# A last layer norm whose mean step is taken into the weights: down tiles and residual centred on the chip

## The chip, the cores and the metric

The kernel runs on the 8 cores of one Trainium2 chip, the same program on each, with its own share of the rows. The metric is the device time in microseconds of the slowest core, per execution; the median of the runs is what is compared. Nothing is exchanged between cores.

## What is computed

One layer of a decoder over a prompt of 1024 rows and 8 samples of 4 new rows, D = 1024 features, everything in float32. The stage that the change touches is the last line of the layer:

```
x <- LN2(alpha*x + mix)
x <- LN3(alpha*x + 0.5*SwiGLU_2(x))

SwiGLU(x) = (silu(x @ gate) * (x @ up)) @ w_down          w_down: 2816 x 1024
LN(z)     = (z - mean(z)) * rsqrt(mean((z - mean(z))^2) + 1e-5) * g + b     over the 1024 features
```

The mean over the features is linear. If each row of w_down has its own mean taken off, and x its own mean over the features, then alpha*x + 0.5*(...)@w_down has mean zero and LN3 needs no mean of its own.

## The kernel before

Each core owns 132 rows (NQ): 128 of the prompt and 4 of one sample. Activations lie feature-major: 128 partitions by KB = 8 blocks of 132 columns. Ahead of the last stage stand the first feed-forward, the convolution branch, attention, the projections and LN2; nothing of them is changed.

**Weight stream.** One list of tiles of 128 x 1024 floats (512 KB), `STREAM`, fixes the order in which SyncE loads them (`load_tile`) and TensorE uses them. In the last stages they rotate through 11 places (`raw`, `w_ring`): tile n is loaded when tile n−11 has been used (`place_free`, semaphore `w_used`). The last part of the list is f2(0,0), f2(0,1), and then, for j = 0 to 21, the two up tiles f2(j+1,0), f2(j+1,1) and the down tile d2(j).

**The second feed-forward (`ff2_pe`, `ff2_act`, `ff2_dve`).** TensorE makes up(0), then for each of the 22 j's up(j+1) and down(j). up(j) is two `whole_linear` calls (L548 in the profile), each 8 products of a 128x128 block with x2 (the output of LN2), which the profile counts as 16 instructions. ScalarE applies silu to one result (L1989), VectorE multiplies by the other and by 0.5 (L2007, semaphore `h_done`), and down(j) (L1968) adds 8 products into the PSUM banks 4 to 6, where all 22 j's accumulate. down(j) waits for its product and, by `tile_ready`, for its tile.

**LN2 and LN3.** LN2 and LN3 share helpers. `ln_pe` (L568) multiplies by a matrix of 1/1024, which puts the mean in every partition; `ln_dve_centre` (L582) subtracts it; `ln_act_square` (L595), `ln_pe_var` (L575) and `ln_act_rstd` (L599, L601) give the reciprocal deviation. In LN2 VectorE scales the 8 blocks one by one (`ln_dve_scale`, L589), ScalarE adds the bias (`ln_act_shift`, L606, semaphore `x2_done`), and TensorE's first up tile waits for each block of x2. In LN3:

```
for h, half in enumerate(HALVES):
    act.wait_ge(S["ln_scaled"], KB + 2 + h)
    for kb in range(half.start, half.stop):
        act.activation(x1o[:, kb, :], x2[:, kb, :], ACT.Identity, bias=lnp[:, 7, kb:kb + 1],
                       scale=lnp[:, 6, kb:kb + 1]).then_inc(S["ln_aff"], 1)
    act.wait_ge(S["ln_aff"], KB + half.stop)
    act.dma_start(O["y_t"][:, half, :], x1o[:, half, :]).then_inc(S["out_saved"], 16)
```

Ahead of that VectorE forms alpha*x2 + down in three groups of blocks (0 to 2, 3 to 5, 6 and 7; L2016, semaphore `y_sum`), the first two as soon as their banks are done, subtracts the mean and multiplies by the deviation in two halves (L2024). `keep_warm` (L1895) are products whose results nobody reads. L522, L844 and others are the products of earlier stages; L460 is a subtraction on weight tiles that GpSimd and VectorE share there, L1075 are the taps of the convolution, L1567 GpSimd's sums of LN1. In the last two stages GpSimd has nothing to do.

Of the kernel before, what the change touches and what calls it, by code (L numbers as in the profile page):

```python
# [8 lines left out]
ACT = mybir.ActivationFunctionType  # L9
# [6 lines left out]
P = 128  # L16
D = 1024
KB = D // P
# [223 lines left out]
def job_kept(job):  # L242
# [33 lines left out]
    "s_scan", "s_log", "s_a", "s_turned", "s_at", "sv_used", "om_done", "om_sum", "so_out", "so_kept",  # L276
    "az_out", "az_done", "a_capped", "a_e", "a_l", "a_sp", "a_scan", "a_carry", "a_loga", "a_a", "a_turned", "a_at", "a_pair", "a_o",
    "bz_small", "bz_out", "bz_done", "b_capped", "b_e", "b_l", "b_sp", "b_scan", "b_loga", "b_a", "b_turned", "b_at", "b_pair", "b_o",
    "pb_done", "mix_a", "mix_done", "res_done", "x2_done", "g_silu", "h_done", "y_sum", "out_saved",
] + [f"xa_in{k}" for k in range(KB)] \  # L280
    + [f"w_landed{r}" for r in range(PLACES)] + [f"page_in{r}" for r in range(ASLOTS)]

# [5 lines left out]
def build(nc, A, O):  # L288
    with ExitStack() as top:
# [29 lines left out]
        pages_i, rows_i = sb("pages_i", [P, PAGES], I32), sb("rows_i", [P, PAGES], I32)  # L319
        b_rep, vis, carry = sb("b_rep", [P, H]), sb("vis", [P, NB]), sb("carry", [P, H])  # L320
        eps, one = sb("eps", [P, 1]), sb("one", [P, 1])


        with ExitStack() as c:
# [1562 lines left out]
        def far_pool(pool):  # L1887
            lows_to(pool, W_END)

        def keep_warm(pe, times, bank):
# [61 lines left out]
        def ff2_pe(pe):  # L1954
            pe.wait_ge(S["ln_log"], 2)

            def up(j):
                for k, sem in ((0, "g_silu"), (1, "h_done")):
                    if j >= 2:
                        pe.wait_ge(S[sem], j - 1)  # L1960
                    whole_linear(pe, PLACE["f2", j, k], 2 * k + j % 2, x2, "x2_done" if j == 0 and k == 0 else None)

            def down(j):
                n = PLACE["d2", j]
                tile_ready(pe, n)
                pe.wait_ge(S["h_done"], j + 1)
                for d in range(KB):
                    mm = pe.matmul(down_sum(d), whole(n, d * P, (d + 1) * P), hidden_h[:, j % 3, :],  # L1968
                                   start=(j == 0 and d % 3 == 0), stop=(j == FT - 1), skip_group_check=True)
                    if j == FT - 1 and d in (2, 5):  # L1970
                        mm.then_inc(S["down_out"], 1)
                mm.then_inc(S["w_used"], 1)

            up(0)
            for j in range(FT):
                if j + 1 < FT:
                    up(j + 1)
                down(j)
            keep_warm(pe, 2, 0)
            ln_pe(pe, 2, x2, 0, "y_sum", [1] * 3 + [2] * 3 + [3] * 2)  # L1980
            keep_warm(pe, 1, 1)
            ln_pe_var(pe, 2, 1, lsq)

        def ff2_act(act):
            for j in range(FT):
                act.wait_ge(S["w_used"], used("f2", j, 0))
                if j >= 2:
                    act.wait_ge(S["h_done"], j - 1)
                act.activation(gated_h[:, j % 2, :], ps[:, j % 2, 0:NQ], ACT.Silu).then_inc(S["g_silu"], 1)  # L1989
            nc.scalar.preload_act_table_set("natural_log_exp_and_others")  # L1990
            ln_act_square(act, 2, x2, lsq)
            ln_act_rstd(act, 2, 1, tlog[:, 0, :], tlog[:, 1, :])
            for h, half in enumerate(HALVES):
                act.wait_ge(S["ln_scaled"], KB + 2 + h)
                for kb in range(half.start, half.stop):
                    act.activation(x1o[:, kb, :], x2[:, kb, :], ACT.Identity, bias=lnp[:, 7, kb:kb + 1],
                                   scale=lnp[:, 6, kb:kb + 1]).then_inc(S["ln_aff"], 1)
                act.wait_ge(S["ln_aff"], KB + half.stop)
                act.dma_start(O["y_t"][:, half, :], x1o[:, half, :]).then_inc(S["out_saved"], 16)

        def ff2_dve(dve):
            for j in range(FT):
                dve.wait_ge(S["w_used"], used("f2", j, 1))
                dve.wait_ge(S["g_silu"], j + 1)
                if j >= 3:
                    dve.wait_ge(S["w_used"], used("d2", j - 3))
                dve.scalar_tensor_tensor(out=hidden_h[:, j % 3, :], in0=gated_h[:, j % 2, :], scalar=0.5,  # L2007
                                         in1=ps[:, 2 + j % 2, 0:NQ], op0=ALU.mult, op1=ALU.mult).then_inc(S["h_done"], 1)
            dve.wait_ge(S["x2_done"], KB)
            for n, some in enumerate((slice(0, 3), slice(3, 6), slice(6, KB))):  # L2010
                if n < 2:
                    dve.wait_ge(S["down_out"], (KB - 1) * (2 * FG - 1) + 2 * KB + n)
                else:
                    dve.wait_ge(S["w_used"], W_END)
                width = (some.stop - some.start) * NQ
                dve.scalar_tensor_tensor(out=x2[:, some, :], in0=x2[:, some, :], scalar=ALPHA,  # L2016
                                         in1=ps[:, 4 + n, 0:width].rearrange("p (d n) -> p d n", n=NQ),
                                         op0=ALU.mult, op1=ALU.add).then_inc(S["y_sum"], 1)
            dve.wait_ge(S["y_sum"], 3)
            ln_dve_centre(dve, 2, x2, 0)  # L2020
            dve.wait_ge(S["ln_rstd"], 3)
            dve.wait_ge(S["ln_sq"], 5)
            for h, half in enumerate(HALVES):
                dve.tensor_tensor(x2[:, half, :], x2[:, half, :],  # L2024
                                  tlog[:, 1, :].unsqueeze(1).broadcast_to([P, KB // 2, NQ]), ALU.mult).then_inc(S["ln_scaled"], 1)

# [2 lines left out]
        @block.sync  # L2031
        def _(sp):
            for h in range(2):
                for n in range(FIRST):
                    load_half(sp, n, h)
            for kb in range(4, KB):
                sp.dma_start(acc_a[:, kb, :], A["xa_t"][:, kb, :]).then_inc(S[f"xa_in{kb}"], 16)
            load_tile(sp, 2)
            for n in range(3, W_END):
                load_tile(sp, n)  # L2040
                if n == 4:
                    for dst, name in CONSTS:
                        sp.dma_start(dst[:], A[name]).then_inc(S["const_in"], 16)
                if n >= 8 and n % 2 == 0 and n < 8 + 2 * KB:
                    kb = (n - 8) // 2
                    sp.dma_start(acc_b[:, kb, :], A["xb_t"][:, kb, :]).then_inc(S[f"xa_in{kb}"], 16)

            sp.wait_ge(S["tail_saved"], 16 * KB)
            sp.wait_ge(S["out_saved"], 80)

        @block.gpsimd
        def _(pool):
            pool.memset(tma[:, 0, 0:240], 0.0).then_inc(S["consts_set"], 1)
            pool.memset(one[:, :], 1.0).then_inc(S["consts_set"], 1)
            pool.memset(eps[:, :], EPS).then_inc(S["consts_set"], 1)
            lna_pool(pool)
            ffb_pool(pool)
            gap_pool(pool)
            far_pool(pool)

        @block.tensor
        def _(pe):
# [143 lines left out]
```

## Time and profile before

| | us |
|---|---|
| median of 3 runs | 1313.83 (1313.16 to 1314.36) |
| profiled execution, its own time | 1313.87 |
| its span, slowest core (5) | 1311.8 |
| spans of the 8 cores | 1308.7 to 1311.8 |

| engine | busy, core 5 |
|---|---|
| TensorE | 1291.0 (98%) |
| VectorE | 621.8 (47%) |
| ScalarE | 487.9 (37%) |
| GpSimd | 329.1 (25%) |

The profile is of one execution. Its span runs from the first to the last instruction of a core; the time of the execution is some 2 us longer. A busy share is a mean over stages of different kinds, so the places of the change are read by stretch: the chain that ended last gives, in order of time, what released what; the timeline gives the start and length of an instruction and how long its engine had been idle; groups by form give mean lengths in nanoseconds.

### The profile page before, as it was taken

The page shows a single profiled execution, that of the slowest core. Times are in us where ns is not written, and L with a number is a line of the kernel's source. Part 1 is how long each engine was busy: PE and PEld are TensorE (multiplying, and loading weights), DVE is VectorE, ACT ScalarE, POOL GpSimd, SP SyncE. Part 2 cuts the span into 40 slices and gives each one's busy share as a digit, 9 for nine tenths or more (in the row PEclk, how much of TensorE's full clock was granted, in tenths as well). Part 3 has the DMA queues.
Part 4 walks back from the last instruction along what each step waited for, and adds up shares of the span by engine and source line. Part 5 has one row for each costly group of instructions (what it writes and reads, how often), then busy time and mean ns, then how long its engine had stood idle before and what let it go on. Part 6 is the DMA issues. An engine that isn't in the chain of part 4 may idle for free.

```text
span 1311.7 us, 21833 instructions; the slowest of 8 cores (1308.7 to 1311.8 us)
## 1 busy us (share of the span) xinstructions
PE 1291.0 (98%) x9123; PEld 1253.4 (96%) x9123; DVE 621.8 (47%) x1064; ACT 487.9 (37%) x714; POOL 329.1 (25%) x169
## 2 busy tenths in 40 slices
PE   8999999999999999999999999999999999999997
PEld 7999999999999999999999988998998999999997
DVE  3323222223676785867841421468667866320001
ACT  5333442223553442534423322347436555210002
POOL 2655655557102010020134524222240000000000
PEclk9999999999999999999999999999999999999999
DMA  6654344341354352433565314112131211578991
GB/s 190 199 158 125 114 130 128 112 129 65 113 148 128 117 162 82 165 124 125 159 154 157 123 49 145 65 65 65 49 124 43 76 50 64 177 257 264 299 293 44
DMA packets 52345, 171.75 MB, mean 131 GB/s; under 512 B 7956, under 2 KB 10644, under 8 KB 52248
## 3 DMA queue, kind: packets, MB, share of 16 engines
q1 hardware_dynamic: 46304, 158.02, 38.8%
q0 software_dynamic: 2304, 8.39, 2.0%
q10 hardware_dynamic: 3640, 3.96, 1.4%
q8 instruction: 72, 1.18, 0.4%
q14 instruction: 25, 0.20, 0.0%
HBM read 167.92 MB, written 2.42 MB: 130 GB/s over the span
## 4 chain that ended last, share of the span: by engine, by line
PE 92%; DVE 3%; ACT 1%; DMA 1%; issue 1%; SPq 1%; POOL 0%; DVEq 0%; ACTq 0%
PE ps L522 38%; PE ps L844 11%; PE ps L548 9%; PE ps L649 7%; PE ps L535 4%; PE ps L1709 4%; PE ps L990 3%; PE ps L1700 3%; PE ps L1968 3%; PE ps L537 2%; PE ps L1504 1%; DMA acc_a<-in_xa_t 1%; PE ps L1771 1%; PE ps L1755 1%; PE ps L1226 1%
## 5 line engine op out<-in xcount | busy, mean ns | idle before, releaser
L460 POOL TENSOR_TENSOR wl<-raw,wh 128x1024 fp32r<-128x1024 f32 x117 | 282.3, 2425 | 587.7 <-ACT wh L455 587.4
L455 ACT CAST wh<-raw 128x1024 fp32r<-128x1024 f32 x202 | 208.4, 1045 | 344.7 <-PE ps L522 122.3
L522 PE MATMUL ps<-xb,wh 128*128 128x320 f32 x1408 | 266.0, 310 | 0.0
L522 PEld LDWEIGHTS ps<-xb,wh 128*128 128x128 f32 x1408 | 220.4, 188 | 4.6 <-issue 4.0
L522 PE MATMUL ps<-xa,wh 128*128 128x388 f32 x800 | 206.9, 340 | 0.3 <-POOL wl L460 0.3
L522 PE MATMUL ps<-xb,wl 128*128 128x320 f32 x704 | 160.4, 309 | 0.0
L522 PEld LDWEIGHTS ps<-xa,wh 128*128 128x128 f32 x800 | 145.9, 188 | 0.6 <-issue 0.6
L522 PE MATMUL ps<-xa,wl 128*128 128x388 f32 x400 | 135.9, 340 | 0.0
L460 DVE TENSOR_TENSOR wl<-raw,wh 128x1024 fp32r<-128x1024 f32 x85 | 103.2, 1223 | 39.3 <-ACT wh L455 39.1
L522 PEld LDWEIGHTS ps<-xb,wl 128*128 128x128 f32 x704 | 117.9, 188 | 0.0
L921 DVE TENSOR_TENSOR acc_b<-acc_b,ps 128x640 f32<-128x640 f32 x80 | 65.6, 821 | 98.2 <-PE ps L844 98.2
L844 PE MATMUL ps<-ghb,wh 128*128 128x320 f32 x320 | 99.4, 311 | 0.5 <-DVE acc_b L921 0.5
L844 PE MATMUL ps<-ghb,wl 128*128 128x320 f32 x320 | 98.8, 309 | 0.0
L844 PE MATMUL ps<-glb,wh 128*128 128x320 f32 x320 | 98.8, 309 | 0.0
L1075 DVE SCALAR_TENSOR_TENSOR taps<-glu,wdw,taps 128x162 f32<-128x162 f32 x224 | 83.6, 449 | 0.0
L716 DVE SCALAR_TENSOR_TENSOR tma<-tma,ps 128x388 f32<-128x388 f32 x22 | 12.3, 558 | 145.5 <-PE ps L522 136.8
L535 PE MATMUL ps<-xa,wh 128*128 128x264 f32 (+1 forms) x320 | 79.2, 338 | 0.0
L522 PEld LDWEIGHTS ps<-xa,wl 128*128 128x128 f32 x400 | 75.1, 188 | 0.0
L537 PE MATMUL ps<-xa,wl 128*128 128x132 f32 (+1 forms) x320 | 73.7, 230 | 0.0
L697 DVE TENSOR_TENSOR acc_a<-acc_a,ps 128x388 f32<-128x388 f32 x88 | 48.1, 557 | 30.9 <-PE ps L649 30.9
L844 PEld LDWEIGHTS ps<-ghb,wh 128*128 128x128 f32 x320 | 60.2, 188 | 2.0 <-issue 1.0
L902 DVE SCALAR_TENSOR_TENSOR tmb<-tmb,ps 128x640 f32<-128x640 f32 x22 | 18.1, 821 | 92.5 <-PE ps L522 92.4
(253 smaller groups left out, 2283.8 us busy)
## 6 DMA issues: line engine op xcount, KB each, us to landing
raw<-in_w_tiles SPq DMA_DIRECT2D x226, 512.0 KB, 4.4
w_ring<-in_w_tiles SPq DMA_DIRECT2D x66, 512.0 KB, 5.4
acc_b<-in_xb_t SPq DMA_DIRECT2D x8, 320.0 KB, 4.8
raw<-in_w_tiles SPq DMA_DIRECT2D x4, 256.0 KB, 7.9
acc_a<-in_xa_t ACTq DMA_DIRECT2D x4, 194.0 KB, 8.1
acc_a<-in_xa_t SPq DMA_DIRECT2D x4, 194.0 KB, 9.8
x_scratch<-cy ACTq DMA_DIRECT2D x1, 528.0 KB, 3.2
out_k_t<-ka ACTq DMA_DIRECT2D x1, 528.0 KB
```

Source lines behind the costliest of these rows:

```text
L455: act.copy(high(n), place(PLACE_OF[n])).then_inc(S["w_high"], 1)
L460: eng.tensor_tensor(low(n), place(PLACE_OF[n]), high(n).bitcast(F32), ALU.subtract) \
L522: mm = pe.matmul(out, w(n, kb * P, (kb + 1) * P), x[:, part, kb, cols], start=(kb == 0 and k == 0), stop=(kb == KB - 1 and k == 2))
L535: pe.matmul(out.rearrange("p (h n) -> p h n", h=2), high(n, kb * P, (kb + 1) * P), both, start=(kb == 0), stop=False, skip_group_check=True)
L537: mm = pe.matmul(out[:, 0:width], low(n, kb * P, (kb + 1) * P), both[:, 0, :], start=False, stop=(kb == KB - 1), skip_group_check=True)
L548: mm = pe.matmul(ps[:, bank, 0:NQ], whole(n, kb * P, (kb + 1) * P), x[:, kb, :], start=(kb == 0), stop=(kb == KB - 1), skip_group_check=True)
L649: mm = pe.matmul(ps[:, 4 + d % 4, 0:TA], w(n + k, d * P, (d + 1) * P), x[:, 2 * (g % 2) + k, :], start=(k == 0 and i == 0), stop=(k == 1 a ...
L697: dve.tensor_tensor(acc_a[:, d, :], acc_a[:, d, :], ps[:, 4 + d % 4, 0:TA], ALU.add) \
L844: mm = pe.matmul(ps[:, 2 * (d % 2) + c, 0:CH], w(n + k, d * P, (d + 1) * P), x[:, (2 * g + k) % 3, BOTH[c]], start=(k == 0 and i == 0), st ...
L921: dve.tensor_tensor(duo(acc_b[:, d, :]), duo(acc_b[:, d, :]), pset(d % 2), ALU.add) \
L1075: dve.scalar_tensor_tensor(out=dst, in0=src, scalar=wdw[:, i, j:j + 1], in1=dst, op0=ALU.mult, op1=ALU.add).then_inc(S["tap_done"], 1)
L1709: mm = pe.matmul(ps[:, bank, 0:2 * P], xb[:, x, kb, part * P:(part + 1) * P], w(tile, off, off + 2 * P), start=(kb == 0 and k == 0), stop= ...
```

## The change

1. VectorE centres each down tile in place, once it has landed (`centre_tile`): the sum of each row, that by 1/1024, and the subtraction of this column from the tile. It does tile 0 ahead of all and tile j+1 right after product j. down(j) waits for the tile's centring (`d2_cent`) in place of its landing.
2. GpSimd adds the 8 blocks of x2 up (`ff2_pool`); behind down(2) TensorE makes the mean of that in bank 7, and behind product 5 and tile 6 VectorE writes x2 less the mean into x1o. The up tiles go on reading x2.
3. alpha*x1o + down then has mean zero. Mean products, centring and the keep-warm products of LN3 are gone. ScalarE squares the three groups as they come, TensorE starts on each in turn.
4. The last step: ScalarE makes blocks 0 to 3 and stores them, as before; blocks 4 to 7 are VectorE's (TENSOR_SCALAR with two column operands), and SyncE stores them.

New semaphores (x2_sum, x2_mean, x2_cent, d2_sum, d2_mean, d2_cent, y_aff) and two tiles of 128 x 2 (row_sum, row_mean) are declared; the rest of the diff:

```diff
pages_i, rows_i = sb("pages_i", [P, PAGES], I32), sb("rows_i", [P, PAGES], I32)
         b_rep, vis, carry = sb("b_rep", [P, H]), sb("vis", [P, NB]), sb("carry", [P, H])
         eps, one = sb("eps", [P, 1]), sb("one", [P, 1])
+        row_sum, row_mean = sb("row_sum", [P, 2]), sb("row_mean", [P, 2])
 
 
         with ExitStack() as c:
...
         def far_pool(pool):
             lows_to(pool, W_END)
 
+        def ff2_pool(pool):
+            for kb in range(1, KB):
+                pool.wait_ge(S["x2_done"], kb + 1)
+                if kb > 1:
+                    pool.wait_ge(S["x2_sum"], kb - 1)
+                pool.tensor_tensor(mixr[:, 0, :], x2[:, 0, :] if kb == 1 else mixr[:, 0, :], x2[:, kb, :], ALU.add) \
+                    .then_inc(S["x2_sum"], 1)
+
 
 
         def keep_warm(pe, times, bank):
...
 
             def down(j):
                 n = PLACE["d2", j]
-                tile_ready(pe, n)
+                pe.wait_ge(S["d2_cent"], j + 1)
                 pe.wait_ge(S["h_done"], j + 1)
                 for d in range(KB):
                     mm = pe.matmul(down_sum(d), whole(n, d * P, (d + 1) * P), hidden_h[:, j % 3, :],
...
                 if j + 1 < FT:
                     up(j + 1)
                 down(j)
-            keep_warm(pe, 2, 0)
-            ln_pe(pe, 2, x2, 0, "y_sum", [1] * 3 + [2] * 3 + [3] * 2)
-            keep_warm(pe, 1, 1)
-            ln_pe_var(pe, 2, 1, lsq)
+                if j == 2:
+                    pe.wait_ge(S["x2_sum"], KB - 1)
+                    pe.matmul(ps[:, 7, 0:NQ], avg[:, :], mixr[:, 0, :], start=True, stop=True).then_inc(S["x2_mean"], 1)
+            for kb in range(KB):
+                if kb % 3 == 0:
+                    pe.wait_ge(S["ln_sq"], 4 + kb // 3)
+                mm = pe.matmul(ps[:, 1, 0:NQ], avg[:, :], lsq[:, kb, :], start=(kb == 0), stop=(kb == KB - 1))
+            mm.then_inc(S["ln_var"], 1)
 
         def ff2_act(act):
             for j in range(FT):
...
                     act.wait_ge(S["h_done"], j - 1)
                 act.activation(gated_h[:, j % 2, :], ps[:, j % 2, 0:NQ], ACT.Silu).then_inc(S["g_silu"], 1)
             nc.scalar.preload_act_table_set("natural_log_exp_and_others")
-            ln_act_square(act, 2, x2, lsq)
+            for n, some in enumerate(THIRDS):
+                act.wait_ge(S["y_sum"], n + 1)
+                act.activation(lsq[:, some, :], x1o[:, some, :], ACT.Square).then_inc(S["ln_sq"], 1)
             ln_act_rstd(act, 2, 1, tlog[:, 0, :], tlog[:, 1, :])
-            for h, half in enumerate(HALVES):
-                act.wait_ge(S["ln_scaled"], KB + 2 + h)
-                for kb in range(half.start, half.stop):
-                    act.activation(x1o[:, kb, :], x2[:, kb, :], ACT.Identity, bias=lnp[:, 7, kb:kb + 1],
-                                   scale=lnp[:, 6, kb:kb + 1]).then_inc(S["ln_aff"], 1)
-                act.wait_ge(S["ln_aff"], KB + half.stop)
-                act.dma_start(O["y_t"][:, half, :], x1o[:, half, :]).then_inc(S["out_saved"], 16)
+            act.wait_ge(S["ln_scaled"], KB + 2)
+            for kb in range(KB // 2):
+                act.activation(x2[:, kb, :], x1o[:, kb, :], ACT.Identity, bias=lnp[:, 7, kb:kb + 1],
+                               scale=lnp[:, 6, kb:kb + 1]).then_inc(S["ln_aff"], 1)
+            act.wait_ge(S["ln_aff"], KB + KB // 2)
+            act.dma_start(O["y_t"][:, HALVES[0], :], x2[:, HALVES[0], :]).then_inc(S["out_saved"], 16)
+
+        THIRDS = (slice(0, 3), slice(3, 6), slice(6, KB))
 
         def ff2_dve(dve):
+
+            def centre_tile(j):
+                n = PLACE["d2", j]
+                landed(dve, n)
+                total, mean = row_sum[:, j % 2:j % 2 + 1], row_mean[:, j % 2:j % 2 + 1]
+                dve.tensor_reduce(total, whole(n, 0, D), mybir.AxisListType.X, ALU.add).then_inc(S["d2_sum"], 1)
+                dve.wait_ge(S["d2_sum"], j + 1)
+                dve.tensor_scalar(mean, total, 1.0 / D, None, ALU.mult).then_inc(S["d2_mean"], 1)
+                dve.wait_ge(S["d2_mean"], j + 1)
+                dve.tensor_scalar(whole(n, 0, D), whole(n, 0, D), mean, None, ALU.subtract).then_inc(S["d2_cent"], 1)
+
+            centre_tile(0)
             for j in range(FT):
                 dve.wait_ge(S["w_used"], used("f2", j, 1))
                 dve.wait_ge(S["g_silu"], j + 1)
...
                     dve.wait_ge(S["w_used"], used("d2", j - 3))
                 dve.scalar_tensor_tensor(out=hidden_h[:, j % 3, :], in0=gated_h[:, j % 2, :], scalar=0.5,
                                          in1=ps[:, 2 + j % 2, 0:NQ], op0=ALU.mult, op1=ALU.mult).then_inc(S["h_done"], 1)
-            dve.wait_ge(S["x2_done"], KB)
-            for n, some in enumerate((slice(0, 3), slice(3, 6), slice(6, KB))):
+                if j + 1 < FT:
+                    centre_tile(j + 1)
+                if j == 5:
+                    dve.wait_ge(S["x2_done"], KB)
+                    dve.wait_ge(S["x2_mean"], 1)
+                    for half in HALVES:
+                        dve.tensor_tensor(x1o[:, half, :], x2[:, half, :],
+                                          ps[:, 7, 0:NQ].unsqueeze(1).broadcast_to([P, KB // 2, NQ]),
+                                          ALU.subtract).then_inc(S["x2_cent"], 1)
+            dve.wait_ge(S["x2_cent"], 2)
+            for n, some in enumerate(THIRDS):
                 if n < 2:
                     dve.wait_ge(S["down_out"], (KB - 1) * (2 * FG - 1) + 2 * KB + n)
                 else:
                     dve.wait_ge(S["w_used"], W_END)
                 width = (some.stop - some.start) * NQ
-                dve.scalar_tensor_tensor(out=x2[:, some, :], in0=x2[:, some, :], scalar=ALPHA,
+                dve.scalar_tensor_tensor(out=x1o[:, some, :], in0=x1o[:, some, :], scalar=ALPHA,
                                          in1=ps[:, 4 + n, 0:width].rearrange("p (d n) -> p d n", n=NQ),
                                          op0=ALU.mult, op1=ALU.add).then_inc(S["y_sum"], 1)
             dve.wait_ge(S["y_sum"], 3)
-            ln_dve_centre(dve, 2, x2, 0)
             dve.wait_ge(S["ln_rstd"], 3)
-            dve.wait_ge(S["ln_sq"], 5)
-            for h, half in enumerate(HALVES):
-                dve.tensor_tensor(x2[:, half, :], x2[:, half, :],
+            dve.wait_ge(S["ln_sq"], 6)
+            for half in HALVES:
+                dve.tensor_tensor(x1o[:, half, :], x1o[:, half, :],
                                   tlog[:, 1, :].unsqueeze(1).broadcast_to([P, KB // 2, NQ]), ALU.mult).then_inc(S["ln_scaled"], 1)
+            dve.wait_ge(S["ln_scaled"], KB + 3)
+            for kb in range(KB // 2, KB):
+                dve.tensor_scalar(x2[:, kb, :], x1o[:, kb, :], lnp[:, 6, kb:kb + 1], lnp[:, 7, kb:kb + 1],
+                                  ALU.mult, ALU.add).then_inc(S["y_aff"], 1)
 
 
 
...
                     kb = (n - 8) // 2
                     sp.dma_start(acc_b[:, kb, :], A["xb_t"][:, kb, :]).then_inc(S[f"xa_in{kb}"], 16)
 
+            sp.wait_ge(S["y_aff"], KB // 2)
+            sp.dma_start(O["y_t"][:, HALVES[1], :], x2[:, HALVES[1], :]).then_inc(S["out_saved"], 16)
             sp.wait_ge(S["tail_saved"], 16 * KB)
             sp.wait_ge(S["out_saved"], 80)
 
...
             ffb_pool(pool)
             gap_pool(pool)
             far_pool(pool)
+            ff2_pool(pool)
 
         @block.tensor
         def _(pe):
```

How it stands in the program, VectorE first, the end of the second feed-forward and LN3. Before (hidden_h is the product, ps the PSUM banks, x is x2):

```order
L2007 SCALAR_TENSOR_TENSOR hidden_h<-gated_h,ps 128x132 [waits w_used,g_silu] x19
L2016 SCALAR_TENSOR_TENSOR x<-x,ps 128x396 [waits down_out,x2_done]
L2016 SCALAR_TENSOR_TENSOR x<-x,ps 128x396 [waits down_out]
L2016 SCALAR_TENSOR_TENSOR x<-x,ps 128x264 [waits w_used]
L582 TENSOR_TENSOR x<-x,ps 128x528 [waits ln_mean,y_sum]
L582 TENSOR_TENSOR x<-x,ps 128x528
L2024 TENSOR_TENSOR x<-x,tlog 128x528 [waits ln_sq,ln_rstd]
L2024 TENSOR_TENSOR x<-x,tlog 128x528
```

The same place now, from the last but one tile on:

```order
L2036 SCALAR_TENSOR_TENSOR hidden_h<-gated_h,ps 128x132 [waits w_used,g_silu]
L2024 TENSOR_REDUCE row_sum<-w_ring 128x1 [waits w_landed9]
L2026 TENSOR_SCALAR row_mean<-row_sum 128x1 [waits d2_sum]
L2028 TENSOR_SCALAR w_ring<-w_ring,row_mean 128x1024 [waits d2_mean]
L2036 SCALAR_TENSOR_TENSOR hidden_h<-gated_h,ps 128x132 [waits w_used,g_silu]
L2054 SCALAR_TENSOR_TENSOR x1o<-x1o,ps 128x396 [waits down_out,x2_cent]
L2054 SCALAR_TENSOR_TENSOR x1o<-x1o,ps 128x396 [waits down_out]
L2054 SCALAR_TENSOR_TENSOR x1o<-x1o,ps 128x264 [waits w_used]
L2061 TENSOR_TENSOR x1o<-x1o,tlog 128x528 [waits ln_sq,ln_rstd,y_sum]
L2061 TENSOR_TENSOR x1o<-x1o,tlog 128x528
L2065 TENSOR_SCALAR x<-x1o,lnp 128x132 [waits ln_scaled]
L2065 TENSOR_SCALAR x<-x1o,lnp 128x132 x3
```

Three instructions have come between two products, the two subtractions of the mean are gone, and four of the eight affine steps have come behind the scaling.

TensorE at the end of the program, before:

```order
L1968 MATMUL ps<-hidden_h,w_ring 128x132 [waits h_done,w_landed9]
L1968 MATMUL ps<-hidden_h,w_ring 128x132 x7
L1895 MATMUL ps<-wdw,avg 128x240 x2
L568 MATMUL ps<-x,avg 128x132 [waits y_sum] x8
L1895 MATMUL ps<-wdw,avg 128x240
L575 MATMUL ps<-lsq,avg 128x132 [waits ln_sq]
L575 MATMUL ps<-lsq,avg 128x132 x3
L575 MATMUL ps<-lsq,avg 128x132 [waits ln_sq]
L575 MATMUL ps<-lsq,avg 128x132 x3
```

and now:

```order
L1978 MATMUL ps<-hidden_h,w_ring 128x132 [waits h_done,d2_cent]
L1978 MATMUL ps<-hidden_h,w_ring 128x132 x7
L1995 MATMUL ps<-lsq,avg 128x132 [waits ln_sq]
L1995 MATMUL ps<-lsq,avg 128x132 x2
L1995 MATMUL ps<-lsq,avg 128x132 [waits ln_sq]
L1995 MATMUL ps<-lsq,avg 128x132 x2
L1995 MATMUL ps<-lsq,avg 128x132 [waits ln_sq]
L1995 MATMUL ps<-lsq,avg 128x132
```

The variance products (of lsq, the squares) follow the last down product directly, in three groups; the down product waits for the centring in place of the landing.

## Rows read from the trace of the kernel before

**Rows 1.** The cores: span and mean granted TensorE clock
```profile
core 5: 1311.8 us, clock 0.997
```

**Rows 2.** The chain that ended last, two down tiles: start us, us, what
```profile
1283.29 1.80 PE ps L1968 x16
1288.69 1.80 PE ps L1968 x16
```

**Rows 3.** The same chain, from the last down tile on
```profile
1294.09 3.60 PE ps L1968 x32
...
1298.50 1.81 PE ps L568 x16
...
1301.84 2.08 PE ps L575 x16
...
1305.44 1.67 ACT x1o L1996 x4
...
1307.13 0.34 ACTq L1999
```

**Rows 4.** Timeline from 1285 us: start, us, engine line op out<-in [idle before <-releaser]
```profile
1294.13 0.29 DVE L2007 SCALAR_TENSOR_TENSOR hidden_h<-gated_h,ps 128x132 f32<-128x132 f32 x1 [5.11 <-PE ps L548]
...
1296.67 1.51 DVE L2016 SCALAR_TENSOR_TENSOR x<-x,ps 128x396 f32<-128x396 f32 x3 [2.25 <-PE ps L1968]
...
1304.69 1.33 DVE L2024 TENSOR_TENSOR x<-x,tlog 128x528 f32<-128x528 f32 x2 [2.96 <-ACT tlog L601]
...
1309.21 0.34 ACTq L1999 DMA_DIRECT2D out_y_t<-x1o  x1
```

**Rows 5.** What the DMA moved from 1285 to 1312 us, 40 slices of 0.675 us
```profile
GB/s 0 0 24 0 0 0 0 0 0 0 0 0 12 0 0 0 0 0 0 0 0 0 0 0 0 0 0 0 0 0 0 0 0 3 372 25 0 344 56 0
```

**Rows 6.** Groups by form: line engine op shapes xcount | busy, mean ns | idle
```profile
L2016 DVE SCALAR_TENSOR_TENSOR x<-x,ps 128x396 f32<-128x396 f32 x2 | 1.1, 567 | 2.3 <-PE ps L1968 2.3
...
L595 ACT ACTIVATE lsq<-x 128x528 f32<-128x528 f32 x2 | 1.3, 642 | 7.2 <-DVE x L582 7.2
...
L1989 ACT ACTIVATE gated_h<-ps 128x132 f32<-128x132 f32 x22 | 6.2, 280 | 105.0 <-PE ps L548 105.0
...
L555 DVE TENSOR_REDUCE own<-ps 128x132 f32<-128x264 f32 x24 | 10.2, 426 | 2.9 <-PE ps L537 2.9
...
L1847 DVE TENSOR_SCALAR eb<-zb 128x640 f32<-128x640 f32 x16 | 7.1, 483 | 0.0
...
L1072 DVE TENSOR_SCALAR taps<-glu,wdw 128x162 f32<-128x162 f32 x8 | 2.4, 298 | 0.0
...
L1451 DVE COPY carry<-ea 128x1 f32<-128x1 f32 x16 | 2.5, 154 | 0.6
...
L1069 DVE TENSOR_SCALAR taps<-glu,wdw,bdw 128x162 f32<-128x162 f32 x8 | 2.9, 365 | 0.3
```

**Rows 7.** Timeline at the start of the second feed-forward
```profile
1177.29 2.22 DVE L589 SCALAR_TENSOR_TENSOR x1o<-x1o,lnp,tlog 128x132 f32<-128x132 f32 x8 [2.97 <-ACT tlog L601]
...
1177.68 2.47 ACT L606 ACTIVATE x<-x1o,lnp 128x132 f32<-128x132 f32 x8 [0.42 <-DVE x1o L589]
...
1178.22 7.87 PE L548 MATMUL ps<-x,w_ring 128*128 128x132 f32 x64
```

**Rows 8.** GpSimd beside VectorE: timelines from 404 us, line L1075, two groups
```profile
404.30 4.83 POOL L460 TENSOR_TENSOR wl<-raw,wh 128x1024 fp32r<-128x1024 f32 x2 [66.45 <-ACT wh L455]
...
405.41 5.69 DVE L1075 SCALAR_TENSOR_TENSOR taps<-glu,wdw,taps 128x162 f32<-128x162 f32 x8
...
L1075 DVE SCALAR_TENSOR_TENSOR taps<-glu,wdw,taps x224: 370/380/2575, 368.1 to 680.9; 128x162 f32<-128x162 f32 x112
...
L1567 POOL TENSOR_TENSOR tmb<-tmb,acc_b 128x320 f32<-128x320 f32 x12 | 10.5, 873 | 1.7
...
L460 POOL TENSOR_TENSOR wl<-raw,wh 128x1024 fp32r<-128x1024 f32 x117 | 282.4, 2426 | 587.7 <-ACT wh L455 587.3
```

**Rows 9.** SyncE's loads, 1200 to 1300 us: time to landing
```profile
DMA to landing us min/median/max: 5.0/5.8/7.1
```

More of the change, by code:

```diff
@@ L278 @@
     "bz_small", "bz_out", "bz_done", "b_capped", "b_e", "b_l", "b_sp", "b_scan", "b_loga", "b_a", "b_turned", "b_at", "b_pair", "b_o",
-    "pb_done", "mix_a", "mix_done", "res_done", "x2_done", "g_silu", "h_done", "y_sum", "out_saved",
+    "pb_done", "mix_a", "mix_done", "res_done", "x2_done", "x2_sum", "x2_mean", "x2_cent",
+    "d2_sum", "d2_mean", "d2_cent", "g_silu", "h_done", "y_sum", "y_aff", "out_saved",
 ] + [f"xa_in{k}" for k in range(KB)] \
```

## The prediction

> **What bounds the kernel now.** I read the cores first: core 5 is the slowest, 1311.8 us, at a granted clock of 0.997 [rows 1]. All other rows are core 5's. Then the chain that ended last. Until the last down product it is one gapless string of matmuls: in the second feed-forward a step is two up tiles and one down tile, from 1283.29 to 1288.69, so 5.40 us, 1.80 of it the down tile and 3.60 the up tiles [rows 2]. There TensorE alone decides. From 1297.69 (1294.09 + 3.60) on, the chain is a relay: mean products, centring, squares, variance products, logarithm and exponential, scaling, affine step, store [rows 3]. From 1297.69 to the end at 1311.76 are 14.1 us, in which every hand-over counts. The change touches both regimes: it shortens the relay, and it gives VectorE and GpSimd work beside the string.
>
> **What it removes: the mean step.** Before, the variance products begin at 1301.84 [rows 3]. In the changed kernel they need only squares of sums. The three sums (L2016) run from 1296.67 for 1.51 us [rows 4], the first of 396 columns taking 0.57 [rows 6], so it is there at 1297.24. Its square: 528 columns take 0.642 and 132 columns 0.280 on ScalarE [rows 6], in between 0.52 for 396, with 0.03 of hand-over done at 1297.79. The second sum is there at 1297.79, its square at 1298.34; the third, at 1298.18, has its square of 264 columns (0.40) at 1298.77. TensorE starts at 1297.84 and takes 2.08 us for its 16 matmuls [rows 3]; groups two and three would be reached at 1298.5 and 1299.2, when their squares are ready. It ends at 1299.92 instead of 1303.92: **4.00 us off**. The keep-warm products that went were between those matmuls and cost nothing of their own now.
>
> **What it splits: the last step.** From the end of the variance to the first scaling stays 0.77 us (1303.92 to 1304.69), so scaling begins at 1300.69, and ScalarE's four affine steps at 1301.44, done by 1303.11 (1.67), store at 1303.13 [rows 3]. VectorE finishes both halves of the scaling at 1302.02 (1.33) [rows 4] and then makes four of its own. A TENSOR_SCALAR with two column operands took 0.365 for 162 columns [rows 6]; at 132 I take 0.35, the next one starting 0.27 later as in the eight of L589 [rows 7]: 1.15, store issued by SyncE near 1303.27. Before, the last store was issued at 1309.21 [rows 4]: 5.94 us earlier. But before, the two stores were 2.08 us apart and now they are 0.13 apart. The GB/s row shows each as a burst of its own, the first at 372 GB/s [rows 5]; 264 KB at that rate are 0.73 us. If the second queues behind the first, the end is 0.73 after the lone case; the time from the last issue to the end was 2.55 (1311.76 − 1309.21), so 1303.14 + 2.55 + 0.73 = 1306.42: **5.34 us saved**. Bounds: 5.94 with no queueing, 5.1 if VectorE's steps run slow.
>
> **What it adds on TensorE.** One matmul pair for the residual's mean: 1.81/8 [rows 3] = **+0.23 us**, in the string. It waits for GpSimd's seven sums, due by 1184 against the place of that product after the third down tile, near 1198.7: nothing.
>
> **What it adds on VectorE: 22 tile centrings.** The sum over 1024 columns: TENSOR_REDUCE takes 0.426 for 264 and a one-column copy 0.154 [rows 6], so 1.03 ns a column and 1.21 in all. The mean 0.15. The subtraction, in place: 640 columns with a constant took 0.483, which with 0.154 fixed is 0.51 ns a column, and 162 with one column operand took 0.298, 0.06 over that line [rows 6]. The ends for 1024 are 0.68 and the sum's 1.21; I take 0.74, nearest to these rows. With hand-overs 2.2 us a tile, 48 in all, at zero on the path: VectorE idles 5.11 of the 5.40 of a step [rows 4]. Is the tile there? Eleven places rotate; the place of down tile j comes free after the first up tile of step j−2, 7.5 us before VectorE's turn (after product j−1). Loads land 5.0 to 7.1 us after issue [rows 9]. Late landing would first be borne by 3.9 us until product j is due, and TensorE asks for tile and product another 5.1 us on. If this cover were gone, each step would pay. The residual's centring (two of 0.7) is beside step 5: 4.2 us with the rest, under 5.40. The last tile (VectorE from 1289.0) is ready by 1291.2, its use is at 1295.9.
>
> **What it adds on GpSimd, and what that costs.** The seven sums of x2 start as soon as two blocks of x2 are there, while VectorE still scales for LN2 (eight L589 from 1177.29, 2.22 in all) and ScalarE and TensorE follow block by block [rows 7]. VectorE instructions with two SBUF inputs do not run beside GpSimd's here: two GpSimd subtractions hold 404.30 to 409.13, and eight taps that start at 405.41 need 5.69 us, where eight at the usual 0.38 are 3.0; the longest of their kind took 2.575 [rows 8]. GpSimd adds of 320 and 1024 columns took 0.873 and 2.426 [rows 8], so 132 columns about 0.46. The first add can start near 1178.4, with blocks 5, 6 and 7 still to be scaled. An add gets in ahead of one, two or all three: 0.46 to 1.38, of which ScalarE's trail swallows some 0.2 (it ends 0.64 after VectorE, 1180.15 against 1179.51, and at least 2.47/8 = 0.31 of that is its own last block). **I take +0.6**, two adds, between 0 and 1.2. The first up tile waits for each block, so it goes straight into the string. The Trainium skill (SBUF — State Buffer, "SBUF: two separate sides") makes the pair of ports that VectorE and GpSimd share an exclusive lock held for a whole instruction. By that rule and no other traffic the toll would be the 1.2, and without it 0; the taps' rows are on its side.
>
> **Sum.** −5.34 + 0.23 + 0.6 = **−4.5 us**. The profiled execution took 1313.87, its span 1311.8; that gives 1309.4, and the median of the runs (1313.83) is 0.04 below that execution, so it carries over. A measurement of this kernel tells about 0.2% (2.6 us) from no change. By bounds: −5.94 + 0.23 + 0 = −5.7 (1308.1) to −5.1 + 0.23 + 1.2 = −3.7 (1310.2).
>
> **Rivals.**
> *A, GpSimd in nobody's way:* the adds wait for their own semaphores and fall behind the scaling. −5.34 + 0.23 = −5.1: 1308.8. For it: only three scalings are left. Against: the taps.
> *B, the relay stays serial,* which is also how the change would fail to do what it says: the squares start only when all three sums are there, at 1298.21, so TensorE starts at 1298.77, reaches its last group at 1300.1 and ends at 1300.86, 0.94 late; with stores that queue and the full toll of GpSimd that is −5.34 + 0.94 + 0.23 + 1.2 = −3.0, 1310.9, and another 0.4 of slack lost anywhere brings it within 0.2%. Against: the first sum is done 0.45 us before the string ends, and ScalarE has nothing else to do then.
> *C, VectorE becomes the bound of the steps (slower):* one mechanism, the order "product j, centring j+1, product j+1" on VectorE. It decides from the point where centring and product exceed 5.40, so a centring over 5.1 us. Priced by the farthest row, GpSimd's 2.426 for 1024 columns [rows 8] for both tile operations with 0.15, 0.35 of hand-overs and product: 2 × 2.43 + 0.8 = 5.65 a step, 0.25 too long, 21 times = +5.3, net +0.8, 1314.7; were each of the two 0.1 slower still, 21 times 0.2 more, 1318.9. Against: nothing on GpSimd runs then, and the reduce row gives half.
>
> **Chances.** Forecast 0.56, A 0.24, B 0.15, C 0.05. The range, 1308.0 to 1311.2, is the bounds of the sum rounded down at the low end, with A in it, and reaches over B's time at the high end; it leaves out C, the worse part of B and some scatter of runs. Faster by over 0.2% needs 1311.2 or less: forecast, A and two thirds of B, 0.90, less a little for scatter, 0.89. Slower by over 0.2% is most of C, 0.04; the same 0.07, the rest of B and C.
>
> **What would show it.** Period of the steps 5.40, VectorE's centring near 2.2 us and no wait of TensorE on it; the last scalings of LN2 stretched from 0.35 to about 0.8 where GpSimd adds, and the second feed-forward starting its second up tile 0.6 late; the variance products 0.15 us after the last down product; both stores within 0.3 us near 1304 and the end 3.3 after. A period over 5.40 means C; a first square that starts after the third sum means B; a span above 1309.2 with these all right means I have misjudged the stores.

## The result, and the profile after

The changed kernel takes 1308.68 us (median), against 1313.80 for the kernel before in the same rounds; the ratio is 0.9955, interval 0.9945 to 0.9965. The medians stand 5.1 us apart, the ratio says 5.9 (4.6 to 7.2). Measured once more with 5 rounds it was 1308.56 and 0.9955 (0.9941 to 0.9968). The forecast was 4.5 us and 1309.4: the right sign and the right places, but too small. By the ratio the time is 1313.83 × 0.9955 = 1307.9, just under the low end of the range, 1308.0.

The metric is the slowest of eight cores, and which one that is changes from run to run. To tell a few tenths of a microsecond apart I use, beside it, the mean span of the eight cores, averaged over a kernel's runs (its standard error is 0.02 to 0.15 us; 0.23 for e8), and three places of the profiled timelines, each a mean over the eight cores: the start of LN2's first scaling; the string, from the start of the first up product to the end of the last down product (taken as the start of its last instruction plus 0.11); and the tail, from there to the end. Runs in which the cores of a die showed a lower clock are left out of the means and the ratios.

| kernel | mean span | LN2 begins | string | tail |
|---|---|---|---|---|
| before (three sets of runs) | 1310.52, 1310.41, 1310.64 | 1175.86 | 119.31 | 14.23 |
| changed (profile after; spans of e1) | 1304.94 | 1175.12 | 119.75 | 9.01 |

So the tail gave 5.22 us and the string took 0.44. That is 4.78, and 0.8 us of the 5.58 in the mean span arise ahead of the first instruction that the change touches: LN2 begins 0.74 us earlier.

The cores after:

```profile
core 5: 1303.3 us, clock 0.999
core 6: 1306.5 us, clock 0.997
```

Core 6 is now the slowest, and the rows of after are its own. The granted clock is where it was [rows 1]. The chain that ended last, from two steps before the end:

```profile
1283.03 1.80 PE ps L1978 x16
...
1288.43 1.80 PE ps L1978 x16
1290.23 3.60 PE ps L550 x32
1293.83 2.49 PE ps L1978 x22
...
1296.41 0.58 DVE x1o L2054
...
1297.01 0.54 ACT lsq L2007
...
1297.60 2.08 PE ps L1995 x16
...
1299.70 0.38 ACT tlog L601
```

A step still takes 5.40 us (1283.03 to 1288.43, as in [rows 2]). The last down product would end at 1297.43 (1293.83 + 3.60), but the chain leaves TensorE at its 22nd instruction of 32, for the first sum and its square, which begin beside the rest. The variance products begin at 1297.60, 0.17 after the string ends, and end at 1299.68: 2.25 us behind the string, where it was 6.23 before [rows 3]. Of the relay L568 and L582 are missing. The timeline of the last step:

```profile
1300.51 1.33 DVE L2061 TENSOR_TENSOR x1o<-x1o,tlog 128x528 f32<-128x528 f32 x2 [2.58 <-ACT tlog L603]
1301.25 1.66 ACT L2011 ACTIVATE x<-x1o,lnp 128x132 f32<-128x132 f32 x4 [0.83 <-DVE x1o L2061]
1301.87 1.12 DVE L2065 TENSOR_SCALAR x<-x1o,lnp 128x132 f32<-128x132 f32 x4
1302.94 0.37 ACTq L2014 DMA_DIRECT2D out_y_t<-x  x1
1303.02 0.34 SPq L2090 DMA_DIRECT2D out_y_t<-x  x1
```

Both stores are issued within 0.08 us, 1.7 us after ScalarE's first affine step; before, the second came 2.08 us behind the first [rows 3, 4]. What the DMA moved from 1290 us on, in slices of 0.425 us:

```profile
GB/s 0 0 0 0 0 0 0 0 0 0 0 0 0 0 0 0 0 0 0 0 0 0 0 0 0 0 0 0 0 0 0 0 184 398 388 298 5 0 0 0
```

The two bursts of [rows 5] are one, 1.7 us long at no more than 398 GB/s. VectorE and GpSimd by form:

```profile
L2024 DVE TENSOR_REDUCE row_sum<-w_ring 128x1 f32<-128x1024 f32 x16 | 19.4, 1211 | 0.0
L2028 DVE TENSOR_SCALAR w_ring<-w_ring,row_mean 128x1024 f32<-128x1024 f32 x16 | 12.0, 753 | 0.6
...
L2036 DVE SCALAR_TENSOR_TENSOR hidden_h<-gated_h,ps 128x132 f32<-128x132 f32 x22 | 6.4, 293 | 60.9 <-PE ps L550 60.9
...
L2026 DVE TENSOR_SCALAR row_mean<-row_sum 128x1 f32<-128x1 f32 x22 | 3.4, 153 | 0.8
L1897 POOL TENSOR_TENSOR mixr<-mixr,x 128x132 f32<-128x132 f32 x6 | 3.2, 530 | 0.9
```

1.21, 0.75 and 0.15 us: a centring is what the forecast made of it, and 61 us of idle time are left beside the string. And the start of the second feed-forward:

```profile
1176.58 2.64 DVE L591 SCALAR_TENSOR_TENSOR x1o<-x1o,lnp,tlog 128x132 f32<-128x132 f32 x8 [2.97 <-ACT tlog L603]
1176.97 2.69 ACT L608 ACTIVATE x<-x1o,lnp 128x132 f32<-128x132 f32 x8 [0.42 <-DVE x1o L591]
...
1177.75 0.58 POOL L1897 TENSOR_TENSOR mixr<-x 128x132 f32<-128x132 f32 x1 [201.98 <-ACT x L608]
1178.47 3.89 POOL L1897 TENSOR_TENSOR mixr<-mixr,x 128x132 f32<-128x132 f32 x6
```

The eight scalings take 2.64 us where they took 2.22 [rows 7], and ScalarE's eight 2.69 for 2.47.

### The profile page after: what moved, and what is told of

Same layout as the page of the kernel before. It is cut to its first block, busy times and chain, and to the rows that moved or that the text cites. A ratio compares the mean times of both kernels' runs of the same rounds, so it can differ in the third digit from the quotient of the medians.

```text
span 1306.5 us, 21873 instructions; the slowest of 8 cores (1303.3 to 1306.5 us)
## 1 busy us (share of the span) xinstructions
PE 1287.8 (99%) x9103; PEld 1250.9 (96%) x9103; DVE 666.5 (51%) x1134; ACT 486.6 (37%) x711; POOL 333.2 (26%) x176
## 4 chain that ended last, share of the span: by engine, by line
PE 94%; DVE 3%; issue 1%; ACT 1%; DMA 0%; DVEq 0%; ACTq 0%
PE ps L524 39%; PE ps L846 11%; PE ps L550 9%; PE ps L651 7%; PE ps L537 4%; PE ps L1711 4%; PE ps L992 3%; PE ps L1702 3%; PE ps L1978 3%; PE ps L539 2%; PE ps L1506 1%; PE ps L630 1%; PE ps L1773 1%; PE ps L1757 1%; PE ps L1228 1%
## 5 line engine op out<-in xcount | busy, mean ns | idle before, releaser
L524 PEld LDWEIGHTS ps<-xb,wl 128*128 128x128 f32 x704 | 117.7, 188 | 0.0
```

The lines of the kernel that those rows point to most:

```text
L524: mm = pe.matmul(out, w(n, kb * P, (kb + 1) * P), x[:, part, kb, cols], start=(kb == 0 and k == 0), stop=(kb == KB - 1 and k == 2))
```

## Experiments

**e1: the changed kernel again.** No edit.

> The changed kernel, once more, to narrow the interval. Theory 'the tail is all': the stretch from the last down product to the end is 9.0 us against 14.2 in the profiles (-5.2), GpSimd's adds cost 0.22 and the mean product 0.23, in all -4.8 us; anything beyond comes from scatter of the stages ahead and goes with more rounds: -4.3 to -5.3, ratio 0.9960 to 0.9967. Rival 'upstream': the newly declared tiles and semaphores make the stages ahead of LN2 some 0.7 us faster: -5.5 or more, ratio 0.9958 or less, with LN2's first scaling earlier than before on all cores alike.

1308.56 us, 0.9955 (0.9941 to 0.9968); mean span 1304.94 ± 0.02, 5.58 less than before. Tail 9.02, string 119.76. LN2 begins at 1175.18, and the same in the profile after. The ratio's interval alone holds both expectations. The mean span does not: more rounds did not take the surplus away (5.58 ± 0.08 against 4.8), and LN2 begins early again, which speaks for 'upstream'.

**e2: what is declared, without what is done.** The two declarations of the change in the kernel before:

```diff
+    "x2_sum", "x2_mean", "x2_cent", "d2_sum", "d2_mean", "d2_cent", "y_aff",
+        row_sum, row_mean = sb("row_sum", [P, 2]), sb("row_mean", [P, 2])
```

> The kernel before with nothing but the two small tiles and the seven semaphores declared, so that addresses and semaphore numbers are those of the changed kernel and no instruction is added. 'The tail is all': no difference, within 0.3 us of the kernel before. 'Upstream': 0.5 to 1.0 us faster, with LN2's first scaling near 1176.6 on the slowest core instead of 1177.3.

1313.54 us, 0.9993 (0.9984 to 1.0003): by the metric no clear difference. The mean span is 1309.88 ± 0.15 against 1310.52 ± 0.08, 0.6 us less, with tail and string to the hundredth as before (14.23, 119.31) and LN2 at 1175.16. A kernel with the same instructions is faster ahead of LN2. 'Upstream' holds.

**e3: the adds late.**

```diff
-                pool.wait_ge(S["x2_done"], kb + 1)
+                pool.wait_ge(S["x2_done"], KB)
```

> The changed kernel, but GpSimd starts its seven adds only when all eight blocks of x2 are there, so none stands beside the scaling of LN2. 'Lock': the eight scalings take 2.22 us again instead of 2.64, the first up tiles 7.71 instead of 7.92, and the end is 0.2 us earlier. Rival 'the first up tiles are late for another cause' (instruction fetch, the new wait): they stay at 7.92.

1308.12 us, 0.9951 (0.9938 to 0.9964). VectorE's and GpSimd's rows:

```profile
1176.66 2.22 DVE L591 SCALAR_TENSOR_TENSOR x1o<-x1o,lnp,tlog 128x132 f32<-128x132 f32 x8 [2.97 <-ACT tlog L603]
...
1179.61 0.47 POOL L1897 TENSOR_TENSOR mixr<-x 128x132 f32<-128x132 f32 x1 [203.78 <-ACT x L608]
```

The scalings take 2.22 us again, the stretch from the first up to the first down product 7.71 for 7.92, the mean span falls by 0.17. The adds were the whole cause of that toll. A first add that stands alone takes 0.47; beside VectorE it took 0.58. The conflict has not vanished, it stands in the first centring, where nobody waits: its subtraction takes 1.00 (0.86 in the changed kernel) instead of the usual 0.75.

**e4: the mean part alone.** ScalarE makes all eight affine steps and both stores, as before the change; VectorE's four and SyncE's store are taken out.

```diff
-            act.wait_ge(S["ln_scaled"], KB + 2)
-            for kb in range(KB // 2):
+            for h, half in enumerate(HALVES):
+                act.wait_ge(S["ln_scaled"], KB + 2 + h)
+                for kb in range(half.start, half.stop):
...
+                act.dma_start(O["y_t"][:, half, :], x2[:, half, :]).then_inc(S["out_saved"], 16)
```

> The changed kernel with the last step as it was before: ScalarE makes all eight affine steps and issues both stores. Theory: it keeps the 4.0 us of the mean step and gives back the rest, so the stretch from the last down product to the end is 14.23 - 4.0 = 10.2 us and the kernel is 3.5 us faster than before (4.0 less 0.22 and 0.23). Rival 'the parts are not separate' (the shared step hides behind something else): the tail is 9.0 to 9.5 us.

1309.85 us, 0.9965 (0.9951 to 0.9978). Tail 10.34: the mean step is worth 3.89 us and the last step the other 1.33 (mean span 1.38). Beyond the expected 3.5 it again has the surplus.

**e5: the last step alone.** In the kernel before:

```diff
+            dve.wait_ge(S["ln_scaled"], KB + 3)
+            for kb in range(KB // 2, KB):
+                dve.tensor_scalar(x1o[:, kb, :], x2[:, kb, :], lnp[:, 6, kb:kb + 1], lnp[:, 7, kb:kb + 1],
+                                  ALU.mult, ALU.add).then_inc(S["y_aff"], 1)
...
+            sp.wait_ge(S["y_aff"], KB // 2)
+            sp.dma_start(O["y_t"][:, HALVES[1], :], x1o[:, HALVES[1], :]).then_inc(S["out_saved"], 16)
```

> The kernel before with the shared last step alone: ScalarE makes and stores blocks 0 to 3, VectorE makes 4 to 7 and SyncE stores them; the mean step stays. Theory 'the two parts add up': the tail is 14.23 - 1.3 = 12.9 us, 1.3 us faster than before. Rival 'overlap': the shared step only pays behind the shorter relay, under 0.7. No tile of VectorE's sums is declared here, so if the 0.6 us ahead of LN2 comes from those addresses it must be missing.

Tail 12.88, 1.35 less, as expected, so the two parts add up: 3.89 + 1.35 = 5.24. The mean span is 1309.35, 1.1 under before. LN2 begins at 1176.11, no earlier than before: the surplus is missing, where the tiles are. The metric can't tell (1313.93 us, 0.9997, 0.9988 to 1.0007): its interval reaches from 1.6 us faster, the whole gain, to 0.9 slower.

**e6: one store.** SyncE's store is left out, so that blocks 4 to 7 of y are computed and not written.

```diff
             sp.wait_ge(S["y_aff"], KB // 2)
-            sp.dma_start(O["y_t"][:, HALVES[1], :], x2[:, HALVES[1], :]).then_inc(S["out_saved"], 16)
             sp.wait_ge(S["tail_saved"], 16 * KB)
-            sp.wait_ge(S["out_saved"], 80)
+            sp.wait_ge(S["out_saved"], 64)
```

> The changed kernel without SyncE's store: the second half of y is computed but not written. Theory 'the stores queue behind each other': the end comes 2.55 us after ScalarE's store is issued, as for the lone store before, so the tail falls from 9.0 to 8.1 us. Rival 'a store costs the same alone or in company': it stays at 9.0.

Tail 8.22 instead of 9.02, 1307.94 us, 0.9953 (0.9939 to 0.9966). A second store of 264 KB in the company of the first costs 0.8 us, what its bytes take (0.73 by [rows 5]). The Trainium skill says (DMA: Bandwidth & Descriptors, "Issuing engines are not separate DMA queues") that starting transfers from several engines saves only the time of issuing them; this 0.8 us agrees.

**e7 and e8: each tile centred twice, and three times** (the later passes subtract a mean of about zero). The edit of e7; in e8 the range is `3 * j + 1` to `3 * j + 4` and the wait `3 * (j + 1)`. The residual is centred once, as before.

```diff
-                pe.wait_ge(S["d2_cent"], j + 1)
+                pe.wait_ge(S["d2_cent"], 2 * (j + 1))
...
+                for k in range(2 * j + 1, 2 * j + 3):
```

> The changed kernel with each down tile centred twice (the second time its mean is about zero). Theory 'beside the string': VectorE has 2.2 us a tile and 5.40 us a step, twice 2.2 and the product's 0.3 are 4.7, so the steps stay at 5.40 and the time within 0.2 us of the changed kernel. Rival C 'VectorE close to the bound, or in TensorE's way': each of 21 steps grows, 1 us or more in all.

> The same, centred three times: 3 x 2.2 and 0.3 are 6.9 us against 5.40. Theory: now VectorE sets the steps at 6.8 to 7.0 us, less what the first steps have in hand: 20 x 1.5 = 30, minus up to 5: 25 to 32 us slower. If the waits of TensorE are bound otherwise, it is less.

Twice: 1308.67 us, 0.996 (0.9946 to 0.9973), mean span 1305.04 against 1304.94, string 119.75. 22 more centrings, 48 us of VectorE, cost 0.1 us or nothing. Thrice: 1344.82 us, 1.0232 (1.0216 to 1.0247), mean span 36.9 us more than the changed kernel's, past the 25 to 32 expected. The timeline of e8:

```profile
1269.40 0.29 DVE L2038 SCALAR_TENSOR_TENSOR hidden_h<-gated_h,ps 128x132 f32<-128x132 f32 x1
...
1269.83 2.04 PE L1978 MATMUL ps<-hidden_h,w_ring 128*128 128x132 f32 x16 [1.13 <-DVE hidden_h L2038]
...
1276.17 0.28 DVE L2038 SCALAR_TENSOR_TENSOR hidden_h<-gated_h,ps 128x132 f32<-128x132 f32 x1
```

TensorE waits 1.13 us for the product, and the products follow one another after 6.77 us, as three centrings of 2.24 each predict. The last two down products:

```profile
1324.31 2.04 PE L1978 MATMUL ps<-hidden_h,w_ring 128*128 128x132 f32 x16 [1.13 <-DVE hidden_h L2038]
```
```profile
1331.08 3.86 PE L1978 MATMUL ps<-hidden_h,w_ring 128*128 128x132 f32 x16 [4.73 <-DVE hidden_h L2038]
```

and what TensorE was busy and granted while the last one ran (after the window: us, busy us and instructions, granted clock, share of the DMA engines, GB/s):

```profile
1331.00:1335.00 4.00, 3.92 (x18) 0.50 0.00 0
```

From the start of the first down product to the end of the last it took 147.2 us, 35.4 more than the 111.8 of the changed kernel, and the rows account for it: 20 intervals of 6.77 for 5.40 make 27.4; the last interval has no up tile to lie beside VectorE's work and takes 6.77 too, where the changed kernel needs 1.80, +5.0; the residual's centring behind product 5, which now has no slack to lie in, +1.2; and the last product runs at half clock (3.6 us for 1.8, the 1.2 GHz level) after TensorE had stood idle for 4.73 us, +1.8. Ahead of that, the first down product comes 0.8 us later than in the changed kernel. I had allowed for the first of the four alone.

**e9, e10 and e12: where the surplus comes from.** e9 declares in the kernel before only the two small tiles, e10 two more of that size, and e12 is the changed kernel with its tiles declared last. Every tile declared behind them then lies 64, 128 and 0 bytes further than in the kernel before.

```diff
+        row_sum, row_mean = sb("row_sum", [P, 2]), sb("row_mean", [P, 2])
```

> The kernel before with only the two small tiles declared (no semaphore): everything allocated behind them, xb among it, lies 64 bytes further. The products of L1709 (xb stationary, 256 columns of a weight tile moving) follow one another every 119.6 ns in the kernel before and in e5, and every 116.8 ns in the four kernels with the tiles. 'Address': 116.8 ns here and LN2's first scaling 0.6 us earlier on the mean of the cores, mean span 1309.9. 'Semaphore numbers': 119.6 ns and 1310.5, no difference from before.

> The same with four small tiles, so everything behind lies 128 bytes further than in the kernel before. 'Address, by its place within 128 bytes': the products are back at 119.6 ns and the mean span at 1310.5. 'Address, any other than the old one': they stay at 116.8 and the span at 1309.9.

> The changed kernel, with its two small tiles declared behind all others, so that every other tile lies where it lay before. 'Address': L1709's products at 119.6 ns, and the kernel keeps the 4.8 us of its own steps (5.2 in the tail, less 0.22 and 0.23) and loses the 0.6: mean span 1305.7, median near 1309.1, against 1305.0 and 1308.5 for the changed kernel. Rival: it stays at 1305.0, and the 0.6 belongs to the steps.

One form of the products that make the far values of attention (their stationary operand is xb), one row for each kernel: before, e9, e10 and e12.

```profile
L1709 PE MATMUL ps<-wh,xb 128*128 128x256 f32 x320 | 59.5, 286 | 0.8 <-ACT vb_all L1729 0.8
```
```profile
L1710 PE MATMUL ps<-wh,xb 128*128 128x256 f32 x320 | 58.4, 284 | 1.1 <-ACT vb_all L1730 1.1
```
```profile
L1710 PE MATMUL ps<-wh,xb 128*128 128x256 f32 x320 | 58.9, 285 | 1.0 <-ACT vb_all L1730 1.0
```
```profile
L1711 PE MATMUL ps<-wh,xb 128*128 128x256 f32 x320 | 59.5, 286 | 0.8 <-ACT vb_all L1731 0.8
```

| kernel | xb moved by | mean distance from one such product to the next (those under 0.15 us, 8 cores) | mean span | ratio |
|---|---|---|---|---|
| before, e5 | 0 | 119.9 ns | 1310.5, 1309.35 (e5) | 1, 0.9997 |
| e12 | 0 | 119.9 ns | 1305.62 | 0.9968 (0.9955 to 0.9981) |
| e1, e2, e3, e9 | 64 | 117.0 ns | 1304.94, 1309.88, 1304.77, 1309.93 | e9: 0.9993 (0.9984 to 1.0002) |
| e10 | 128 | 118.3 ns | 1309.57 | 0.9998 (0.9989 to 1.0008) |

The distance is the same to 0.2 ns on all cores of a kernel and follows what was moved, not the semaphores and not the changed steps: e9 has it without either, and e12, which has both, has lost it. This is where the surplus arises: the stretch from the first to the last of these products takes 121.1 us in before and e12, 120.3 in e9 and e1, 120.6 in e10. That it is xb's own address is not shown, as everything declared behind the small tiles moved with it; and the products of the same form with xa as stationary operand, moved just as far, hardly changed (117.8, 117.7 and 118.2 ns in before, e9 and e10). With its tiles last the changed kernel is 5.0 us under before in the mean span (1310.64 in those rounds), near the 4.8 of its own steps, and its LN2 begins at 1176.04. e10 met neither of its two expectations: its distance lies between, and its mean span is the lowest of before, e9 and e10.

**e11: the best of it.** The adds late, the first four blocks scaled in twos, and y stored in four pieces as they come.

```diff
+            for some in (slice(0, 2), slice(2, 4), slice(4, KB)):
+                dve.tensor_tensor(x1o[:, some, :], x1o[:, some, :],
...
+            sp.wait_ge(S["ln_aff"], KB + 2)
+            sp.dma_start(O["y_t"][:, 0:2, :], x2[:, 0:2, :]).then_inc(S["out_saved"], 16)
+            for q in (2, 3):
+                sp.wait_ge(S["y_aff"], 2 * q - 2)
+                sp.dma_start(O["y_t"][:, 2 * q:2 * q + 2, :], x2[:, 2 * q:2 * q + 2, :]).then_inc(S["out_saved"], 16)
```

> The changed kernel with GpSimd's adds late (as in e3) and the last step in finer pieces: the first four blocks are scaled in twos, so ScalarE starts on 264 columns less, and y is stored in four pieces of two blocks as they come, three of them by SyncE. Theory 'the stores queue': the burst of the last store is half as long and the others are gone by then, tail 9.0 to 8.4 us; with the 0.2 of the adds 0.8 us under the changed kernel, mean span 1304.1. Rival 'fixed part of a store': four stores in a row cost more than two, tail 9.0 or more.

```profile
1300.55 1.66 ACT L2012 ACTIVATE x<-x1o,lnp 128x132 f32<-128x132 f32 x4 [0.56 <-DVE x1o L2062]
1301.46 0.35 SPq L2092 DMA_DIRECT2D out_y_t<-x  x1
...
1302.15 0.85 SPq L2095 DMA_DIRECT2D out_y_t<-x  x2
1302.24 0.35 ACTq L2015 DMA_DIRECT2D out_y_t<-x  x1
```

1307.68 us, 0.9949 (0.9935 to 0.9964). Tail 8.36, mean span 1303.97, 0.97 under the changed kernel. It is the fastest of the kernels that compute everything, though the metric alone could not separate it from the changed one.

## Why the prediction was right or wrong

- **The mean step, −4.00.** Measured −3.98 in the chain of the profile after (2.25 for 6.23 us behind the string) and −3.89 in e4's tail. Right, and by the way described: the first sum and square run beside the end of the string.
- **The last step and the stores, −1.34.** −1.33 (e4) and −1.35 (e5). Right in size and cause. My sum let the end follow from ScalarE's issue at 1303.14, 6.07 us before the old last issue at 1309.21 and 2.07 of it beyond the mean step, and gave 0.73 back to queueing; e6 found 0.80. The whole tail was −5.22 for −5.34.
- **The mean product, +0.23.** 119.75 less 119.31 is 0.44, of which 0.21 goes with the adds (e3): 0.23. Right.
- **22 centrings at nothing.** Right. 2.2 us each, e7 shows room for as many again, e8 where it ends. The rival C's mechanism is real, its point lies beyond two centrings a step.
- **GpSimd's adds, +0.6: mis-sized, it is +0.22.** Two adds did get in, as I took it, but each held VectorE by only 0.2 us (a scaling took 0.55 us where 0.8 was expected, the scalings' span grew by 0.42, not by 0.92), and ScalarE's trail swallowed half. I had charged a whole add of 0.46 to VectorE for each. In the profile after an add begins before the VectorE instruction in progress is over and is itself stretched, to 0.58, so that the two waits overlap. The Trainium skill (SBUF — State Buffer, "SBUF: two separate sides") makes the shared port pair an exclusive lock that is held for a whole instruction; the stretched instructions of both engines agree with it in direction, the measured toll, 0.22 us, lies far below the 1.2 that the prediction gave by it for three adds.
- **The stages ahead, 0: this step failed.** The sum took for granted that what the change does not touch stays as it is. Its two tiles, 16 bytes a partition together, sit in the middle of the list of declarations and move everything behind by 64 bytes, and that is worth 0.6 to 0.7 us of mean span (e2, e9; e12 takes it back). The forecast's own sum with the toll put right is −5.34 + 0.23 + 0.22 = −4.9; the measured terms with the address make −5.22 + 0.44 − 0.65 = −5.4, against 5.58 in the mean span, 5.1 between the medians and 5.9 (4.6 to 7.2) by the ratio. What is left between 5.4 and 5.9 lies within that interval and has no cause shown.

## What to carry to other kernels

A linear step of a norm (the mean) can be taken out of the relay at the end of a kernel by doing it to the operands while the matmuls run; ask only that the vector engine's work on a tile, product and all, stays under the period of a step, and try the cover by doubling the work. Where two engines hand over block by block into TensorE, keep a third that slows one of them away until the last block is through (0.2 us here). And compare any edit that declares a buffer with a kernel that only declares it, or declare it last: 64 bytes moved here weighed an eighth of the gain.

## What was not expected of the hardware

- The distance of matmuls depended on where buffers lie: 119.9, 117.0 and 118.3 ns for the same products with their stationary operand xb, and all that is declared behind it, at the old place, 64 and 128 bytes further. Which buffer and what in its address decides it, and why e10's span is lower than its matmuls explain, stays open.
- TensorE fell to the lower of its two clock levels after an idle gap of 4.73 us in the string (e8, at the last down product: 3.6 us instead of 1.8 for the same 16 matmuls), and for a while after one of 2.36 us behind product 5 (3.08 us for the down product after it, granted clock 0.83 from 1230 to 1240 us). The gaps of 1.13 us at the other steps did not move it, the granted clock stayed at 1.00 there.
- GpSimd's adds on 128x132 took 0.47 alone, 0.58 beside VectorE's two-input instructions, and stretched one of those from 0.35 to 0.55 us, less than an add's own length.
- A TENSOR_SCALAR with a column operand over 1024 columns took 0.75 us, and 0.86 to 1.00 where GpSimd was adding; TENSOR_REDUCE took its 1.21 us in both places.
